# A routing stage: one scaling of the router, squares added in pairs on GpSimd, tokens moved by VectorE

### What does this kernel compute?

```python
x = x + gt_m * y                                        # end of the mixer
hf = modulate(x, norm_ffn[i], sh_f, sc_f).reshape(b * s, d)
x = x + gt_f * hier_moe(hf, router_g[i], router_e[i], w1[i], w3[i], w2[i]).reshape(b, s, d)

# hier_moe(h, ...): two-level routing
pg = softmax(h @ router_g)                              # 4 groups
gi = argmax(pg)                                         # top-1 group
le_sel = (h @ router_e) of the group gi                 # 8 experts
pk, ik = top_k(softmax(le_sel), 2)
wts = pg_sel * pk / sum(pk)
...                                                     # tokens packed by expert
yb = (silu(xb @ w1[e]) * (xb @ w3[e])) @ w2[e]          # per expert
```

### What was edited?

The 8 scalings of the router columns become one GpSimd operation with a broadcast gain. The squares of `xT` are added in pairs by GpSimd before TensorE sums them, so that it takes half as many matmuls. The matmuls that spread the shift over the rows move to the front of TensorE's stream. VectorE, after the choice of experts, moves the token quarters out of PSUM, with factor and shift in one operation; ScalarE's moves and GpSimd's adds of the shift are gone. The counts stand between the third and the last quarter's transposes.

```diff
         @block.gpsimd
-            for k in range(KC):
-                pool.tensor_scalar(rg[:, k, :], rw[:, k, :], gain(k), None, ALU.mult)...
+            pool.tensor_tensor(rg[:, :, :], rw, gains.unsqueeze(2).broadcast_to([P, KC, NG]), ALU.mult)...
...
-            for t in range(TT):
-                pool.wait_ge(moved.sem, moved.at(2 * (t + 1)))
-                pool.wait_ge(rowed.sem, rowed.at(3))
-                pool.tensor_tensor(R["tokens"][:, t, :], R["tokens"][:, t, :], srow[:, :], ALU.add)...
+            for q in (0, 1):
+                pool.wait_ge(squared.sem, squared.at(2 * q + 2))
+                pool.tensor_tensor(wide(2 * q), wide(2 * q), wide(2 * q + 1), ALU.add)...
         @block.tensor
             (bias matmuls)
+            for q in range(2):
+                for j in range(4):
+                    mm = pe.matmul(s_ps[:, q, j * P:(j + 1) * P], shift(4 * q + j).broadcast_to([P, P]), K.ident[:, :], ...)
+                mm.then_inc(moved_bias.sem, moved_bias.tick())
             (logits; they wait for one scaling, not for eight)
+            sums = (0, 1, 4, 5)
             for t in range(TT):
-                for k in range(KC):
-                    if t == 0 and k % 2 == 0:
-                        pe.wait_ge(squared.sem, squared.at(k // 2 + 1))
+                for k in sums:
+                    if t == 0 and k % 4 == 0:
+                        pe.wait_ge(shifted.sem, shifted.at(k // 4 + 1))
                     mm = pe.matmul(n_ps[:, t:t + 1], sq[:, k, t * P:(t + 1) * P], K.ones[:, 0:1], ...)
             for q, (a, c) in enumerate(quads):
+                if q == 3:
+                    pe.wait_ge(chosen.sem, chosen.at(1))
+                    (the five count matmuls)
                 if q >= 2:
                     pe.wait_ge(moved.sem, moved.at(q - 1))
                 (four transposes)
-                if q < 2:
-                    (four matmuls of the shift rows)
-            (wait for chosen, the five count matmuls)
         @block.scalar
             (squares, bias, root, gx)
-            for q, (a, c) in enumerate(quads):
-                (move of quarter q times root; for q < 2 also of the shift rows)
+            for q in range(2):
+                (move of the shift rows)
             (exponentials)
         @block.vector
             (choice of group and experts)
+            dve.wait_ge(rowed.sem, rowed.at(3))
+            for q, (a, c) in enumerate(quads):
+                dve.wait_ge(turned.sem, turned.at(q + 1))
+                dve.scalar_tensor_tensor(out=by_row(R["tokens"][:, a, :], c), in0=t_ps[:, q % 2, :].rearrange("t (q k) -> t k q", k=KC),
+                                         scalar=root[:, a:a + 1], in1=by_row(srow[:, :], c), op0=ALU.mult, op1=ALU.add)...
             (weights and places)
```

More of the change, by code:

```diff
@@ L2149, in _, with stage_moe_head @@
                 dve.tensor_tensor(dst[:, c, :], cv[:, c, :], proj[:, c, :], ALU.mult)
-def stage_moe_head(K, l, y, gate, gain, shift, R):
+def stage_moe_head(K, l, y, gate, gains, shift, R):
     nc = K.nc
@@ L2166, in stage_moe_head @@
         rw = K.routers[:, l]
+        gain = lambda k: gains[:, k:k + 1]
         rg = K.sb("rt_rg", [P, KC, NG], ctx=st)
@@ L2200, in _ @@
             K.issue(sp, K.used)
+        wide = lambda q: sq[:, 2 * q:2 * q + 2, :]
         @block.gpsimd
         def _(pool):
-            for k in range(KC):
-                pool.tensor_scalar(rg[:, k, :], rw[:, k, :], gain(k), None, ALU.mult).then_inc(weighed.sem, weighed.tick())
+            pool.tensor_tensor(rg[:, :, :], rw, gains.unsqueeze(2).broadcast_to([P, KC, NG]), ALU.mult).then_inc(weighed.sem, weighed.tick())
             pool.memset(lg[:, :, :], -BIG).then_inc(made.sem, made.tick())
@@ L2210, in _ @@
                               allow_small_or_imprecise_dtypes=True).then_inc(made.sem, made.tick())
-            for t in range(TT):
-                pool.wait_ge(moved.sem, moved.at(2 * (t + 1)))
-                pool.wait_ge(rowed.sem, rowed.at(3))
-                pool.tensor_tensor(R["tokens"][:, t, :], R["tokens"][:, t, :], srow[:, :], ALU.add).then_inc(shifted.sem, shifted.tick())
+            for q in (0, 1):
+                pool.wait_ge(squared.sem, squared.at(2 * q + 2))
+                pool.tensor_tensor(wide(2 * q), wide(2 * q), wide(2 * q + 1), ALU.add).then_inc(shifted.sem, shifted.tick())
         @block.tensor
@@ L2220, in _ @@
             mm.then_inc(biased.sem, biased.tick())
+            for q in range(2):
+                for j in range(4):
+                    mm = pe.matmul(s_ps[:, q, j * P:(j + 1) * P], shift(4 * q + j).broadcast_to([P, P]), K.ident[:, :],
+                                   start=True, stop=True)
+                mm.then_inc(moved_bias.sem, moved_bias.tick())
             for t in range(TT):
@@ L2223, in _ @@
                     if t == 0:
-                        pe.wait_ge(weighed.sem, weighed.at(k + 1))
+                        if k == 0:
+                            pe.wait_ge(weighed.sem, weighed.at(1))
                         pe.wait_ge(added.sem, added.at(k + 1))
@@ L2228, in _ @@
             mm.then_inc(full.sem, full.tick())
+            sums = (0, 1, 4, 5)
             for t in range(TT):
-                for k in range(KC):
-                    if t == 0 and k % 2 == 0:
-                        pe.wait_ge(squared.sem, squared.at(k // 2 + 1))
-                    mm = pe.matmul(n_ps[:, t:t + 1], sq[:, k, t * P:(t + 1) * P], K.ones[:, 0:1], start=k == 0, stop=k == KC - 1)
+                for k in sums:
+                    if t == 0 and k % 4 == 0:
+                        pe.wait_ge(shifted.sem, shifted.at(k // 4 + 1))
+                    mm = pe.matmul(n_ps[:, t:t + 1], sq[:, k, t * P:(t + 1) * P], K.ones[:, 0:1], start=k == 0, stop=k == sums[-1])
             mm.then_inc(sized.sem, sized.tick())
             for q, (a, c) in enumerate(quads):
+                if q == 3:
+                    pe.wait_ge(chosen.sem, chosen.at(1))
+                    pe.matmul(c_ps[:, 0:N_EXP], K.incl[:, 0, :], hot[:, 0, 2, :], start=True, stop=True)
+                    pe.matmul(c_ps[:, N_EXP:2 * N_EXP], K.incl[:, 0, :], hot[:, 1, 2, :], start=True, stop=False)
+                    pe.matmul(c_ps[:, N_EXP:2 * N_EXP], K.ones[:, :], hot[:, 0, 2, :], start=False, stop=True)
+                    pe.matmul(c_ps[:, 2 * N_EXP:3 * N_EXP], K.ones[:, :], hot[:, 0, 2, :], start=True, stop=False)
+                    pe.matmul(c_ps[:, 2 * N_EXP:3 * N_EXP], K.ones[:, :], hot[:, 1, 2, :], start=False,
+                              stop=True).then_inc(counted.sem, counted.tick())
                 if q >= 2:
@@ L2260, in _ @@
                 act.wait_ge(added.sem, added.at(2 * i + 2))
-                act.activation(sq[:, 2 * i:2 * i + 2, :], K.xT[:, 2 * i:2 * i + 2, :], ACT.Square,
+                act.activation(wide(i), K.xT[:, 2 * i:2 * i + 2, :], ACT.Square,
                                scale=D ** -0.5).then_inc(squared.sem, squared.tick())
@@ L2268, in _ @@
                 act.activation(gx[:, k, :], K.xT[:, k, :], ACT.Copy, scale=gain(k)).then_inc(scaled.sem, scaled.tick())
-            for q, (a, c) in enumerate(quads):
[L2270 to L2278, removed]
+            for q in range(2):
+                act.wait_ge(moved_bias.sem, moved_bias.at(q + 1))
+                act.activation(by_row(srow[:, :], 4 * q), s_ps[:, q, :].rearrange("t (q k) -> t k q", k=KC),
+                               ACT.Copy).then_inc(rowed.sem, rowed.tick())
             act.wait_ge(tops.sem, tops.at(1))
@@ L2337, in _ @@
             dve.tensor_tensor(hot[:, :, 2, :], hot[:, :, 0, :], hot[:, :, 1, :], ALU.add).then_inc(chosen.sem, chosen.tick())
+            dve.wait_ge(rowed.sem, rowed.at(3))
+            for q, (a, c) in enumerate(quads):
+                dve.wait_ge(turned.sem, turned.at(q + 1))
+                dve.scalar_tensor_tensor(out=by_row(R["tokens"][:, a, :], c), in0=t_ps[:, q % 2, :].rearrange("t (q k) -> t k q", k=KC),
+                                         scalar=root[:, a:a + 1], in1=by_row(srow[:, :], c), op0=ALU.mult,
+                                         op1=ALU.add).then_inc(moved.sem, moved.tick())
             dve.wait_ge(exps.sem, exps.at(2))
@@ L2789, in second_block @@
         R = routing(K, part)
-        stage_moe_head(K, 0, K.hT, mod(0, 0, 2), gain(0, 0, 1), mod(0, 0, 3), R)
+        stage_moe_head(K, 0, K.hT, mod(0, 0, 2), K.gains[0][:, 0, 1, :], mod(0, 0, 3), R)
         stage_experts(K, 0, R, mod(0, 0, 5))
@@ L2800, in second_block @@
             linear_stage(K, K.hT, KC, copy_to(proj))
-            stage_moe_head(K, 1, proj, mod(1, 0, 2), gain(1, 0, 1), mod(1, 0, 3), R)
+            stage_moe_head(K, 1, proj, mod(1, 0, 2), K.gains[1][:, 0, 1, :], mod(1, 0, 3), R)
         stage_experts(K, 1, R, mod(1, 0, 5))
```

### Where does the old version spend its time?

How to read it: one execution, slowest core, us unless ns; L and a number is a source line. 1 busy time by engine, 2 the same in 40 slices (tenths; PEclk the granted TensorE clock), 3 DMA queues, 4 the chain that set the end, 5 groups by cost and what they waited for, 6 DMA issues and landing times. The chain is left out here.

```text
span 2586.2 us, 26853 instructions
## 1 busy us (share of the span) xinstructions
PE 2306.6 (89%) x11316; PEld 1534.4 (59%) x11316; DVE 632.1 (24%) x1455; ACT 478.4 (18%) x889; POOL 196.3 (8%) x256
## 2 busy tenths in 40 slices
PE   6999696876999599889998899999979689999997
PEld 5755385565888475567877554455448645444553
DVE  2555112012220313662221211111110221111112
ACT  1232400111220224533231100000011020000000
POOL 2033001001111113300001000000000100000000
PEclk8999797998999789986787999999999889999998
DMA  5479541322542111010004799999954269999993
GB/s 191 163 261 334 212 173 61 125 71 65 163 152 83 65 66 65 33 66 1 1 1 163 326 427 427 428 427 427 427 232 163 98 287 428 427 427 428 426 428 156
DMA packets 120019, 575.55 MB, mean 223 GB/s; under 512 B 5152, under 2 KB 28281, under 8 KB 95321
## 3 DMA queue, kind: packets, MB, share of 16 engines
q1 hardware_dynamic: 118431, 570.59, 55.4%
q0 software_dynamic: 768, 2.02, 0.4%
q10 hardware_dynamic: 698, 1.18, 0.2%
HBM read 572.72 MB, written 1.05 MB: 222 GB/s over the span
## 5 line engine op out<-in xcount | busy, mean ns | idle before, releaser
L426 PE MATMUL linear_ps<-hT,ring 128*128 128x256 f32 x1344 | 300.4, 387 | 39.0 <-PEq L345 18.3
L426 PEld LDWEIGHTS linear_ps<-hT,ring 128*128 128x128 f32 x1344 | 260.7, 195 | 78.4 <-issue 41.7
L2488 PE MATMUL ex_u<-ring_extra,ex_xt 128*64 128x512 f32 x1024 | 224.9, 593 | 7.0 <-DMA ring_extra<-in_w 7.0
L2488 PE MATMUL ex_u<-ring,ex_xt 128*64 128x512 f32 x1024 | 225.0, 593 | 5.5 <-DMA ring<-in_w 3.9
L1651 PE MATMUL dl_front<-dn_src,ring 128*128 128x256 f32 (+1 forms) x512 | 177.4, 503 | 2.0 <-DVE dp_cv L1818 2.0
L2488 PEld LDWEIGHTS ex_u<-ring_extra,ex_xt 128*64 128x64 f32 x1024 | 76.3, 137 | 152.2 <-issue 152.2
L2488 PEld LDWEIGHTS ex_u<-ring,ex_xt 128*64 128x64 f32 x1024 | 78.0, 137 | 148.1 <-issue 148.1
L1113 PE MATMUL ffn_ps<-hT,ring 128*128 128x256 f32 x704 | 155.2, 384 | 5.9 <-PEq L345 5.9
L1113 PEld LDWEIGHTS ffn_ps<-hT,ring 128*128 128x128 f32 x704 | 135.8, 193 | 25.3 <-issue 6.3
L2577 DVE TENSOR_TENSOR ex_hid<-ex_sil,ex_u 128x512 f32<-128x512 f32 x32 | 34.7, 1084 | 435.9 <-PE ex_u L2488 435.9
L1651 PEld LDWEIGHTS dl_front<-dn_src,ring 128*128 128x128 f32 x512 | 99.2, 198 | 65.9 <-issue 58.9
(11 more groups left out here) (493 smaller groups left out, 2785.2 us busy)
## 6 DMA issues: line engine op xcount, KB each, us to landing
ring<-in_w SPq DMA_DIRECT2D x96, 2048.0 KB, 24.0
ring_extra<-in_w SPq DMA_DIRECT2D x96, 2048.0 KB, 25.3
ring<-in_ada_w SPq DMA_DIRECT2D x24, 2048.0 KB, 8.2
ring<-in_ffn_w_up SPq DMA_DIRECT2D x22, 1024.0 KB, 6.5
ring<-in_w_in SPq DMA_DIRECT2D x8, 2048.0 KB, 8.9
ring<-in_w_in_a SPq DMA_DIRECT2D x8, 2048.0 KB, 8.1
ring<-in_w_in_b SPq DMA_DIRECT2D x6, 2048.0 KB, 20.7
ring<-in_ffn_w_down SPq DMA_DIRECT2D x5, 2048.0 KB, 8.9
```

Of the source, the lines that this page charges most:

```text
L426: mm = pe.matmul(ps[:, q % banks, 0:n], w[:, k, j * P:(j + 1) * P], src[:, k, 0:n], start=k == 0, stop=k == kc - 1)
L2488: mm = pe.matmul(u[H * a:H * a + H, i, :], xt[:, b, k, H * a:H * a + H], w[a][:, 512 * k:512 * k + 512], start=k == 0, stop=k == KC - 1, s ...
```

### How fast was the old version?

| what | value |
|---|---|
| measured, median | 2588.98 us |
| profiled execution, its own time | 2588.07 us |
| profiled execution, span | 2586.2 us |
| granted TensorE clock, mean | 0.921 |
| TensorE / VectorE / ScalarE / GpSimd busy | 89% / 24% / 18% / 8% |
| first routing stage | 1405.2 to about 1436 us |
| second routing stage | 2058.1 to about 2088.6 us |
| 8 scalings of router columns, GpSimd, each stage | 4.51 us |
| 4 transposes of the first quarter, TensorE, first stage | 1.11 us |
| one token move by ScalarE, 128x512 | 0.67 us |

### Did it help?

The kernel needs nearly the same time, 0.29% less.

The changed kernel takes 2584.76 us (median of 9 runs, 2577.86 to 2591.25), the kernel before 2591.75 us in the same comparisons (9 runs, 2588.52 to 2594.90). The ratio is 0.9971, 95% interval 0.9960 to 0.9983: by this ratio 7.5 us less, between 4.4 and 10.4 (the two medians differ by 7.0).

What follows compares the result with a forecast made beforehand. The prediction took the routing chain, which keeps the expert weights waiting, as the bound: 1.5 us ahead of the root plus 2.2 behind it make 3.7 per stage, 7.4 in all, giving 2581.6 us, range 2578.5 to 2585.5.

Steps and rivals of the forecast that it cites:

- The weights' transfers wait for the routing chain: Both routing stages: expert weights' transfers start only when the expert stage begins, so time saved reaches the kernel's end, twice.
- Root 1 to 2 us earlier in each stage: Routing stage up to ScalarE's square root: shorter sums and waits, less the moved shift matmuls; 1.5 us entered the sum.
- The halved sums: TensorE's sums of squares ahead of the root: 6.97 us at clock 0.50, about 3.5 with half the matmuls.
- "some" of the logits: TensorE's logits behind the shift matmuls: some may run before the clock falls; no size of its own.
- GpSimd's pair adds: Squares added in pairs ahead of TensorE's sums: estimated at 1.2 us each, done before the logits.
- The single scaling: Router columns scaled in one GpSimd operation: the logits lose their waits for GpSimd, 0.4 to 0.5 us.
- Behind the root 2.2 us by taking GpSimd's hold off VectorE: After expert choice: VectorE's small operation, read as held up by GpSimd's adds, ends 2 to 2.5 us earlier; 2.2 summed.
- the counts: TensorE's count matmuls, between the third and last quarter's transposes, among VectorE's token moves: about 1.2 us.
- The forecast's slow side: VectorE's token moves, ahead of the weights, take 2 us or more each: about 2591 us; slower by over 0.3%: 0.06.

### Why the prediction came out near the measured time

The forecast was 2581.6 us, a gain of 7.4 us; measured were 2584.76 us and a gain of 7.5 us (ratio 0.9971, interval 0.9960 to 0.9983). The size agrees, but in part by luck: the gain ahead of the root was sized too small, the one behind it too large, a loss of 5 us a stage away was not seen, and these errors cancelled. Numbers in us below that are not whole times of a kernel come from one profiled execution of each kernel; the root is ScalarE's square root of the summed squares, the one point in the middle of the routing stage that everything behind waits for.

**The main cause of the gain is the part of the routing stage ahead of the root: half as many matmuls for the sums of squares, and the shift rows' matmuls moved to the front, with which TensorE's clock stays full for the logits.** With that part alone changed, and all token moves left with ScalarE and GpSimd, the kernel took 2583.04 us, 0.9966 of before; with the part behind the root alone changed it took 2591.12 us, 0.9996 of before (interval 0.9987 to 1.0004). The whole change, 0.9971, is not told apart from its early part alone.

1. **The weights' transfers wait for the routing chain: borne out as far as the end of the expert stage.** The forecast had the whole of what the routing chain saves reach the end, twice. In the profiled pair the two stages reach the first expert matmul 7.0 and 3.2 us sooner, and with the early part alone changed a gain shows in the measured time. The first lead of 7.0 us is still one of 7.4 us when the expert stage adds up its last products. What then took most of it is point 5.

2. **Root 1 to 2 us earlier in each stage: mis-sized.** It came 5.6 us earlier in the first stage (15.4 to 9.8 us from the stage's start) and 3.0 in the second (15.6 to 12.6). The halved sums were put at 3.5 us less, which is about right for the stages: with all eight squares summed again they took 6.30 us instead of 2.64 in the first stage, and the root came 3.7 and 1.4 us later. (The kernel as a whole took 2584.92 us so, not told apart from the changed one's 2584.76; point 5 says why.) What was underrated is the clock. The forecast let "some" of the logits run before it falls; in fact all 32 matmul instructions took 3.66 us in the first stage, against 6.8 before. In the first 7 us of the stage the granted clock was 1.00 with 63 matmul instructions done; before it was 0.83 with 42. With the shift rows' matmuls put back between the transposes the clock was 0.82 and 0.79 there and the root came at 12.2 us in both stages. So these matmuls cost 2 us in front and win more than that back on the logits and sums in the first stage, 2.4 us net; in the second, where the clock dipped to a mean of 0.76 over the first 7 us, they lose 0.4. It didn't dip in three other kernels with these matmuls in front; in two of them, the one with eight more matmuls at the start and the one with eight scalings, the second stage reached its first expert matmul 1.6 and 3.3 us sooner than in the changed kernel. Why it dips in one and not in another, no run shows.

   GpSimd's pair adds, put at 1.2 us each and done before the logits, took 1.57 and 1.26 us, and the second ended 6.7 us into the first stage, during the logits and 0.4 us before the sums began. So TensorE did not wait for them there. But VectorE's updates of `xT` beside them grew from 3.25 to 4.71 us, which the forecast did not have.

3. **The single scaling was given 0.4 to 0.5 us: in that order it brings nothing.** With the eight scalings back, the root came 9.9 and 10.3 us into the stages, against 9.8 and 12.6 with the single one (2585.82 us, one run).

4. **Behind the root 2.2 us by taking GpSimd's hold off VectorE: right in mechanism, wrong in what it is worth.** The hold is real: wherever GpSimd still adds the shift rows, VectorE's small operation takes 1.27 or 1.03 us and ends within 0.02 us of the adds, and where it doesn't, 0.16. In the first stage before, the operation started 1.1 us into an add of 2.3 us and ended with it. The Trainium skill, "SBUF — State Buffer", section "SBUF: two separate sides", calls the port pair that the two engines share an exclusive lock, held for a whole instruction; the trace agrees for this operation, with these ends. But the stretch from the root to the first extra weight transfer, with which the expert stage begins, went from 15.4 and 14.9 us to 13.6 in both, 1.5 on average and not 2.2. One term under it was too small: the counts, put at 1.2 us, took 2.2, as the clock behind the root was 0.50 throughout. And the stretch fell to 13.7 us with ScalarE and GpSimd still moving the tokens. It was mostly the shift rows' matmuls leaving the transposes that shortened it: with these alone put back it was 15.0 and 14.1 us. VectorE's moves end 20.3 us into the first stage; with ScalarE's moves and GpSimd's adds the last add ends at 20.5. With only the part behind the root changed, VectorE's moves wait 2.66 us for the shift rows, and the stretch shortens by 0.4 and 0.9 us.

5. **A loss of 5 us a stage away, which the sum did not have.** Behind each expert stage lies a stage for experts with too many tokens, over which every engine branches here. TensorE's branch in the first layer took 0.39 us before and 5.35 us now. It took 5.00 to 5.82 us in all four kernels whose TensorE stream is 16 matmul instructions shorter up to there, which is what the halved sums save, and 0.39 to 0.48 in the four others. One of these is the changed kernel with eight one-column matmuls added in the setup stage (16 matmul instructions), in a wait for inputs: it took 2577.22 us, 0.9943 of before (0.9931 to 0.9956), 7 us less than without them. So in the first layer it is where the branch lies in the stream that counts, and not what runs just ahead of it. With all eight squares summed the branch was short too (0.48 us), and gave back 4.9 of the 5.2 us that its stages lost.

   The DMA records of the traces show what TensorE waits for. In all nine long branches (four in the first layer, five in the second) one transfer of 16,384 bytes on the instruction queue q8 starts inside the branch, 1.0 to 3.3 us behind its start, and lands 1.3 to 1.5 us before its end; in none of the seven short ones does such a transfer start. The Trainium skill, "Runtime: NRT & Kernel Launch", section "Instruction fetch mechanics", says that a taken branch whose target lies outside the prefetched instructions must wait until a DMA has fetched it; the trace agrees, by these transfers. The second layer's branch is less regular: 3.4 to 3.8 us in five kernels, 0.35 to 0.44 in three, of which two have as many TensorE matmul instructions as two that are long. What decides there stays open. In the kernel with the added matmuls it is short (0.35 us), but TensorE is held right behind it, where another such transfer lands 1.5 us before it goes on, so that only 1.4 us are won there. That kernel's trace is some 10 us shorter than the changed one's from the first routing stage on. Of these 5.8 are won by the start of the second routing stage; most of the rest lies in the second routing and expert stages, and no run ties it to the added matmuls.

The books for the profiled pair: 7.0 and 3.2 us from the two stages, less 5.0 and 0.1 at the branches, is 5.1 us. They do not close. From the start of the first routing stage to the end the changed kernel's execution is only 2.9 us shorter (1178.03 us against 1180.95), below the measured interval of 4.4 to 10.4 us. Of the 2.2 us between, 0.8 lie in the norm's matmuls behind the long branch, which run longer at the lower clock; the rest is spread over later stages and not explained. One execution of each kernel differs from its median by as much: that of before was 3.7 us shorter, that of the changed one 5.9 longer. The forecast had 7.4 from 3.7 a stage, without a loss.

**The forecast's slow side**, near 2591 us, needed token moves of 2 us or more each. They take 0.75 us; the pauses between the last ones, 0.55 and 2.13 us, are TensorE's transposes and counts at a clock of 0.50.

Left open: whether the dense shift matmuls keep the clock up by what they are, or because they fill a gap in which TensorE waited (0.4 to 0.5 us for scalings before, 1.00 us for VectorE without them in front).

### What carries over to other kernels?

In a chain of small matmuls, look where independent dense matmuls can stand: moved from between the transposes to the front, they filled a wait, kept the clock full for the logits, and had the rows ready that the end of the stage waits for. Before moving work from one engine to another, test it alone: here the moves from ScalarE and GpSimd to VectorE brought nothing by themselves, nor on top of the rest. When a change of some microseconds does not show up in full, compare the branches of both traces: removing 16 matmul instructions cost 5 us at a branch 500 us later, and adding 16 useless ones gave them back.

### What did the runs show of the hardware that was not expected?

- A taken branch of TensorE takes 0.35 to 0.48 us or 3.4 to 5.8 us. In the first layer this went with its place in the instruction stream; in all nine long ones a 16,384-byte transfer on the instruction queue lands 1.3 to 1.5 us before the branch ends. SyncE, ScalarE and VectorE take 0.05 to 0.07 us for theirs over the same stage.
- When GpSimd and VectorE's two-input updates of `xT` meet, which of them waits went by which started first. In the kernel before the first update starts 0.02 us ahead of the first scaling: all updates keep to 0.48 us, and the first four scalings take 0.63 to 0.82 us instead of 0.37. In the changed one the single scaling starts 0.02 us ahead: the first update takes 0.93 us. The last update starts 0.4 us into the first pair add and takes 1.48 us. So the eight updates take 3.25, 3.7 or 4.71 us beside eight scalings, one scaling, or one scaling and two pair adds.
- The granted clock falls while TensorE is busy without a pause: in the second routing stage of the changed kernel it is 0.76 over 7 us of which TensorE is busy 7.00. And it stays down so, on matmuls of 36 columns and of one: from 1412 to 1420 us of the kernel before TensorE is busy 8.00 of 8.00 us, at 0.50.
